# Gate products of a recurrent block: one float32 matmul each, or three float32r matmuls

### What is the reference?

```python
u = einsum('bsd,de->bse', h, w_in) + b_in           # x branch and y branch, 1024 wide each
xc = conv_b + xp[:, 0:S] * conv_w[0]                # causal convolution over 4 taps
for tap in range(1, 4):
    xc = xc + xp[:, tap:tap + S] * conv_w[tap]
xb = xc.reshape(B, S, 8, 128)
r  = sigmoid(einsum('bsnc,nce->bsne', xb, w_ga) + b_ga)   # the gate products: a 128x128 matrix
ig = sigmoid(einsum('bsnc,nce->bsne', xb, w_gx) + b_gx)   # for each of the 8 blocks, two of them
a = exp(log_a(r));  b_seq = sqrt(-expm1(2 * log_a(r))) * (ig * xc)
hs = scan(a, b_seq);  out = (hs * gelu(y)) @ w_o + b_o
```

### What does the change do?

The gate products become three float32r matmuls each. The gate weights move to another buffer, and their high parts are made by ScalarE and their low parts by VectorE in steps 8 and 10 of the first MLP. Both parts of the convolved input are made by VectorE at the end of `to_x`, for the two feature blocks of a tile at once, and TensorE waits for the low part instead of for `xc`.

```diff
--- before.py
+++ after.py
@@ -116,6 +116,7 @@
     exp_made, p_made, o_high = sem("exp_made"), sem("p_made"), sem("o_high")
     z_made, z_high, z_low = sem("z_made"), sem("z_high"), sem("z_low")
     tap_made, xc_made, t_made = sem("tap_made"), sem("xc_made"), sem("t_made")
+    gw_high, gw_low, xc_low = sem("gw_high"), sem("gw_low"), sem("xc_low")
     gi_made, a_made, aa_made, mass_made, root_made, drive_made = (
         sem("gi_made"), sem("a_made"), sem("aa_made"), sem("mass_made"), sem("root_made"), sem("drive_made"))
     y_made, hs_gated, g_high, g_low = sem("y_made"), sem("hs_gated"), sem("g_high"), sem("g_low")
@@ -199,7 +200,9 @@
     q, k, v = slot("q", 5), slot("k", 6), slot("v", 7, [2, D])
     oh, ol = slot("oh", 10, dt=F32R), slot("ol", 11, dt=F32R)
     T = slot("T", 8, [16, 256])
-    gw = slot("gw", 14, [2, NC, P])
+    gw = slot("gw", 8, [2, NC, P])
+    gwh, gwl = slot("gwh", 14, [2, NC, P], F32R), slot("gwl", 4, [2, NC, P], F32R)
+    xch, xcl = slot("xch", 11, [4, S], F32R), slot("xcl", 11, [4, S], F32R, off=4096)
     both = [place(f"both{i}", o_tmp + 2048 + 1536 * i, [384]) for i in range(2)]
     mk, mv = slot("mk", 3), slot("mv", 4, [2, D])
     bo = slot("bo", 6, [D], off=4096)
@@ -612,11 +615,11 @@
         half("mk", 2, 1, M2, 5)
 
         def gates(n):
-            p.wait_ge(xc_made, n + 1)
-            p.wait_ge(gatew_in, 16)
+            p.wait_ge(xc_low, n // 2 + 1)
+            p.wait_ge(gw_low, 2)
             for m, b in ((0, 6 * (1 - n % 2)), (1, 7 - 6 * (n % 2))):
                 done = fill(("gate", n, m), b)
-                PE.matmul(bank[b][:, 0:S], gw[:, m, n, :], xc[:, n, :], start=True, stop=True).then_inc(done, 1)
+                mm3(bank[b][:, 0:S], gwh[:, m, n, :], gwl[:, m, n, :], xch[:, n % 4, :], xcl[:, n % 4, :], True, True).then_inc(done, 1)
 
         cols_as_ready("rin", 0, X2, (7, 6), "mix1")
         for i in range(1, 4):
@@ -1027,6 +1030,10 @@
                         ACTE.activation(zh[i % 3][:, j, :], zf[c % 4][:, :], ACT.Copy).then_inc(z_high, 1)
                 if i > 0:
                     at_tile(f"w2_{n}", i - 1)
+                if n == 0 and i in (8, 10):
+                    m_ = i // 2 - 4
+                    a.wait_ge(gatew_in, 16)
+                    ACTE.activation(gwh[:, m_, :, :], gw[:, m_, :, :], ACT.Copy).then_inc(gw_high, 1)
 
         mlp(0, 0)
         ACTE.preload_act_table_set(LOGS)
@@ -1558,6 +1565,10 @@
                                           ALU.subtract).then_inc(z_low, 1)
                 if i > 0:
                     at_tile(f"w2_{n}", i - 1)
+                if n == 0 and i in (8, 10):
+                    m_ = i // 2 - 4
+                    d.wait_ge(gw_high, m_ + 1)
+                    DVE.tensor_tensor(gwl[:, m_, :, :], gw[:, m_, :, :], gwh[:, m_, :, :].bitcast(F32), ALU.subtract).then_inc(gw_low, 1)
 
         mlp(0, 0, "wo")
         lo_to(2 * (T_OF["mk", 1] + 2))
@@ -1597,6 +1608,14 @@
                         step(x)
                     else:
                         x.then_inc(xc_made, 1)
+            n = 2 * i
+            both_ = slice(n % 4, n % 4 + 2)
+            if i >= 2:
+                d.wait_ge(*full["gate", n - 3, 1])
+            d.wait_ge(xc_made, n + 2)
+            step(DVE.tensor_copy(xch[:, both_, :], xc[:, n:n + 2, :]))
+            own()
+            DVE.tensor_tensor(xcl[:, both_, :], xc[:, n:n + 2, :], xch[:, both_, :].bitcast(F32), ALU.subtract).then_inc(xc_low, 1)
 
         for i in range(4):
             to_x(i)
```

### Where does the old version spend its time?

How to read it: one execution, slowest core, us unless ns; L and a number is a source line. 1 busy time by engine, 2 the same in 40 slices (tenths; PEclk the granted TensorE clock), 3 DMA queues, 4 the chain that set the end, 5 groups by cost and what they waited for, 6 DMA issues and landing times.

```text
span 975.3 us, 13401 instructions
## 1 busy us (share of the span) xinstructions
PE 967.2 (99%) x5146; PEld 825.9 (85%) x5146; DVE 681.0 (70%) x1161; ACT 589.4 (60%) x1042; POOL 66.3 (7%) x80
## 2 busy tenths in 40 slices
PE   8999999999999999999999999999999999999997
PEld 6887788888888898888888888888888888988886
DVE  5777776665668789666665688778767554877564
ACT  6777765544457897655554467547876555684443
POOL 1322110000000242000000000000011000000000
PEclk9999999999999999999999999999999999999999
DMA  9753545655555445555655556455543544335551
GB/s 361 304 190 133 191 173 180 230 175 208 178 194 184 147 168 189 183 190 183 227 177 207 177 200 247 173 177 186 199 167 104 193 152 165 133 130 210 178 189 44
DMA packets 27119, 180.33 MB, mean 185 GB/s; under 512 B 2992, under 2 KB 3888, under 8 KB 6320
## 3 DMA queue, kind: packets, MB, share of 16 engines
q1 hardware_dynamic: 26336, 176.98, 50.9%
q0 software_dynamic: 288, 2.10, 0.6%
q10 hardware_dynamic: 432, 0.39, 0.1%
HBM read 178.41 MB, written 1.05 MB: 184 GB/s over the span
## 4 chain that ended last, share of the span: by engine, by line
PE 99%; DMA 1%; DVE 0%; ACT 0%; SPq 0%; issue 0%; DVEq 0%
PE bank L366 17%; PE bank L293 16%; PE bank L295 16%; PE bank L294 16%; PE bank L372 9%; PE bank L338 9%; PE bank L346 4%; PE bank L308 1%; PE bank L498 1%; PE bank L514 1%; PE bank L619 1%; PE bank L548 1%; DMA front<-in_front 1%; PE bank L309 1%; PE bank L559 1%; PE bank L434 0%
## 5 line engine op out<-in xcount | busy, mean ns | idle before, releaser
L1379 DVE TENSOR_TENSOR lo<-raw,hi 128x1024 fp32r<-128x1024 f32 x318 | 375.9, 1229 | 20.0 <-ACT hi L852 19.9
L852 ACT ACTIVATE hi<-raw 128x1024 fp32r<-128x1024 f32 x318 | 320.2, 1050 | 100.0 <-PE bank L295 98.1
L366 PE MATMUL bank<-X,hi 128*128 128x512 f32 x720 | 177.7, 391 | 0.0
L366 PEld LDWEIGHTS bank<-X,hi 128*128 128x128 f32 x720 | 134.7, 188 | 26.2
L883 ACT ACTIVATE bt<-bank 128x256 f32<-128x256 f32 x135 | 51.3, 382 | 140.1 <-PE bank L372 80.3
L1393 DVE TENSOR_TENSOR zr<-bank,bt 128x256 f32<-128x256 f32 x64 | 27.1, 424 | 108.4 <-ACT bt L883 108.4
L293 PE MATMUL bank<-hi,zh 128*128 128x512 f32 x256 | 100.0, 390 | 0.0
L295 PE MATMUL bank<-hi,zl 128*128 128x512 f32 x256 | 99.8, 390 | 0.0
L294 PE MATMUL bank<-lo,zh 128*128 128x512 f32 x256 | 99.6, 389 | 0.0
L372 PEld LDWEIGHTS bank<-X,lo 128*128 128x128 f32 x720 | 92.3, 191 | 3.5
L372 PE MATMUL bank<-X,lo 128*128 128x256 f32 x720 | 93.4, 283 | 0.0
(11 more groups left out here) (349 smaller groups left out, 1544.6 us busy)
## 6 DMA issues: line engine op xcount, KB each, us to landing
raw<-in_w SPq DMA_DIRECT2D x64, 1024.0 KB, 4.8
raw<-in_rin SPq DMA_DIRECT2D x8, 1024.0 KB, 4.8
raw<-in_wk SPq DMA_DIRECT2D x4, 1024.0 KB, 11.0
raw<-in_wq SPq DMA_DIRECT2D x4, 1024.0 KB, 9.2
raw<-in_wo SPq DMA_DIRECT2D x4, 1024.0 KB, 4.7
raw<-in_mk SPq DMA_DIRECT2D x4, 1024.0 KB, 4.7
raw<-in_mv SPq DMA_DIRECT2D x4, 1024.0 KB, 4.7
raw<-in_rout SPq DMA_DIRECT2D x4, 1024.0 KB, 4.8
```

Source lines behind the costliest of these rows:

```text
L366: return PE.matmul(bank[banks[j]][:, :], wh[:, c:c + P], x[:, k_, :, :].rearrange("p a b -> p (a b)"), start=k_ == 0, stop=j == 1 and k_ = ...
L852: ACTE.activation(hi[u_ % HIS][:, c], raw[u_ % RAW][:, c], ACT.Copy).then_inc(hi_cut, 1)
L1379: DVE.tensor_tensor(lo[u_ % RAW][:, c], raw[u_ % RAW][:, c], hi[u_ % HIS][:, c].bitcast(F32), ALU.subtract).then_inc(lo_cut, 1)
```

### What were the times without the change?

| | before |
|---|---|
| time, median of 3 runs | 976.43 us |
| the profiled execution: its time, its span | 976.58 us, 975.3 us |
| TensorE matmul (PE) busy | 967.2 us, 99% |
| TensorE weight load (PEld) busy | 825.9 us, 85% |
| VectorE (DVE) busy | 681.0 us, 70% |
| ScalarE (ACT) busy | 589.4 us, 60% |
| GpSimd (POOL) busy | 66.3 us, 7% |
| chain that ended last | PE 99%, DMA 1% |

### What did the forecast say?

The prediction took TensorE to bound the kernel, at 99% of the span. Its terms, -1.1 for products, +0.6 for the last wait and +0.2 for weight cuts, gave -0.3 us: 976.1 us, between 975.0 and 977.8.

### Did it help?

New time over old: 1.0042, so close to no change.

| | before | after |
|---|---|---|
| time, median of 5 runs | 976.43 us (976.23 to 976.76) | 981.09 us (979.29 to 981.23) |
| the profiled execution: its time, its span | 976.58, 975.3 us | 981.09, 979.8 us |
| mean granted clock over the span | 0.999 | 0.997 |

By the medians the kernel is slower by 4.66 us. The ratio, taken over all runs, is 1.0042 with a 95% interval of 1.0031 to 1.0052, which would be 4.1 us: the five runs after lie on two levels, and the median is of the upper one. These are 979.29 and 979.40 us with a mean granted clock of 1.000 and 0.999, and 981.09, 981.10 and 981.23 us with 0.997 and 0.998. The profiled run is of the upper level too.

What follows compares the result with a forecast made beforehand.

Steps and rivals of the forecast that it cites:

- What TensorE saves: Gate products on TensorE: 1.72 us a block falls to 1.44 us, so four blocks give back 1.1 us.
- What the parts cost VectorE: Behind each pair's taps: a 512-wide copy and subtraction on VectorE, 1.2 us with hand-overs, four times.
- Where that falls: At the gates: mostly room in the first three blocks; TensorE waits about 0.6 us at the last.
- The weight cuts in the first MLP: Gate-weight cuts, about 1 us on each of two engines, twice, where TensorE waits for neither; given 0.2 us.
- The sum: Whole kernel: -1.1 + 0.6 + 0.2 = -0.3 us, so 976.1 us, no change beyond 0.2%; chance of the same 0.80.
- The strongest way to the other side: VectorE's 1.2 us also delays the scan behind the gates, MLP weight cuts starve TensorE: 2.5 us more, 978.6; slower 0.12.

### Why was the prediction wrong?

The prediction was 976.1 us, no change; measured were 981.09 us, 4.66 us slower than before. The main cause is VectorE: with 1.2 us and more added per tile, for the high and low parts of the convolved input, it became slower than TensorE over the four tiles that feed the convolution. So the last gate products start 29.50 us after the start of the second of these tiles instead of 26.25. In the profiled execution, and by the times in three runs of five, the wait ahead of them also brought TensorE's clock down to half for about 3.5 us.

- **What TensorE saves: right.** The forecast was 1.1 us, from 1.72 us for a block of four float32 products with the return behind it, against twelve float32r matmuls 0.12 us apart. With the products alone, VectorE making no parts (the products then read stand-in tiles, so this part of the computation is left out), the kernel took 975.0 us against 976.17 for the kernel before beside it, 1.2 us less, and TensorE did not wait.
- **What the parts cost VectorE: right for one pair.** The estimate was 1.2 us per pair of feature blocks; the copy takes 0.43 us and the subtraction 0.69, 1.18 with the hand-overs. Behind the second pair, though, the subtraction took 1.11 us and the two weight cuts behind it 2.89 instead of 2.35: 0.96 us more, which the prediction did not have.
- **Where that falls: wrong, and this is the step that failed.** The prediction said that in the first three blocks the 1.2 us mostly have room, and counted them only once, at the last gates, for a wait of 0.6 us. But the taps, the parts and the weight cuts for later tiles stand in one queue on VectorE, so what is added to one tile delays the next. That queue went from 6.84 us for a tile to 8.08, while TensorE's tile went from 7.31 to 7.03. The 1.59 us in which VectorE had waited for a tile were used up, and VectorE was done with the last pair 4.15 us later than before: four times 1.2, and the 0.96, less the 1.59. The lag came out at the last two of the four blocks of gates: TensorE idled 1.36 and 2.07 us there. With the parts made but the products left in float32, the kernel took 979.73 us and the last gates start at the same moment to 0.02 us: VectorE sets it, and the shorter products ahead of it change nothing. With parts for the last pair alone, TensorE loses 0.26 us there and the time is 976.64 us against 976.17, no measurable change. The margin of a block that the old timeline shows is there only until the tiles ahead have spent it.
- **The clock: missing.** Behind the gap of 2.07 us the granted clock stood at 0.50 to 0.53 from 349 to 352 us, with matmuls 0.21 us apart instead of 0.12. With sixteen additional matmuls put into the gap, the last gates started at the same moment, the clock stayed at 1.00, and all eight runs were at 978.6 to 979.4 us. The fall costs 1.5 us in the profiled execution, and about 1.75 us between the two levels of runs. The Trainium skill (TensorE: Matmul & The Clock Gate, "HAM oscillation — how this bites in real kernels") describes a kernel in which TensorE waits for data between two stretches of work, is throttled by the wait and starts the next stretch slow. The trace agrees in the fall to 0.50 behind this gap. It differs in that the first matmuls behind the gap, from 348.40 to 349 us, still ran at 1.00, and in that the page's waits are longer than the 2.07 us that were enough here.
- **The weight cuts in the first MLP: forecast at 0.2 us, in fact nothing that shows.** TensorE waits for nothing there after the change, and the kernel with the products alone, which keeps them, is faster by the full saving.
- **The sum.** Up to the first output product of the recurrent block (`rout`) the profiled kernel loses 61.9 - 57.4 = 4.5 us: 3.25 us later at the last gates, 0.3 back from the shorter products of that block, 1.5 for the clock, and 0.1 that I can't place.
- **The strongest way to the other side** (978.6 us) named the right engine but the wrong place: a delay of the scan behind the gates, and weight cuts that leave the MLP waiting. Behind `rout`, where the kernel is 4.5 us late, the delay neither grows nor shrinks: the span is 4.5 us longer too.

### What carries over to other kernels?

When work is added to an engine that repeats a chain for each tile, compare its whole chain per tile with the bounding engine's time per tile, before and after: 6.84 against 7.31 us had room, 8.08 against 7.03 had not, and from there the lag adds up over the tiles whatever margin the old timeline shows at each. A saving on the engine that used to bound is then worth nothing ahead of the last wait. A wait on TensorE costs more than its length where its clock falls behind it (1.5 us behind 2.07 here), so count that as a term of its own.

### What did the runs show of the hardware?

- A gap of 2.07 us on TensorE was followed by half clock in the profiled execution, and, by the runs' times, in three of five. The gap of 1.36 us one block of gates earlier was followed by a granted clock of 1.00. With the parts alone, so was a gap of 1.78 us in the place of the longer one; of the four runs there, one is 1.2 us above the others. What decides between the two was not tried.
- A float32 product of 128 x 128 by 256 columns holds TensorE for 0.385 us (1.54 us for four) and 0.18 us on the return to float32r; three float32r matmuls of the same shape take 3 x 0.12 = 0.36 us. The difference is small: of the 0.28 us gained per block of four products, 0.10 is the products and 0.18, about two thirds, the return.
- VectorE's subtraction of 128 x 512 took 1.11 us instead of 0.69, and the two weight cuts behind it 2.89 instead of 2.35, where GpSimd's multiplies ran at 330.15 and 331.28 us; and the six taps of a pair took 2.57 us without GpSimd's multiplies beside them and 3.56 with them. The Trainium skill (GPSIMD Engine Reference, "1. Specifications") says that GpSimd shares its access to SBUF with VectorE, with contention, among others, for VectorE's instructions that have two inputs there; the trace agrees with its 1.11 against 0.69 us, while the copy, with one input, took 0.43 us every time. In the kernel before it was GpSimd that lost: two weight cuts began ahead of its multiply and took their usual 2.35 us, and the two multiplies took 3.43 us together, where the two after took 0.93 and 0.94. No run took GpSimd's multiplies away, so this stays a reading of the trace. GpSimd's rows, the first of the kernel before and the others of the kernel after:

```profile
329.01 3.43 POOL L2043 TENSOR_TENSOR ig<-ig,xc 128x256 f32<-128x256 f32 x2 [199.59 <-ACT ig L863]
330.15 0.93 POOL L2062 TENSOR_TENSOR ig<-ig,xc 128x256 f32<-128x256 f32 x1 [200.77 <-ACT ig L866]
331.28 0.94 POOL L2062 TENSOR_TENSOR ig<-ig,xc 128x256 f32<-128x256 f32 x1 [0.20 <-ACT ig L866]
```
